# Scaling the probabilities of one attention step on GpSimd instead of VectorE

### Which function is being tuned?

```python
def memory_attention(qm, mk, mv):
    scale = 1.0 / math.sqrt(qm.shape[-1])
    sc = jnp.einsum('bshd,bmhd->bhsm', qm, mk).astype(jnp.float32) * scale
    p = jax.nn.softmax(sc, axis=-1)
    out = jnp.einsum('bhsm,bmhd->bshd', p.astype(mv.dtype), mv)
    return out.reshape(qm.shape[0], qm.shape[1], D_MEM)
```

### What was edited?

In the double step VectorE stops after the reciprocal. GpSimd waits for it, multiplies the two halves of the unit (128x256 each) by the inverse sums, and signals TensorE. GpSimd's program now takes the eight units in order, with the copies of the first pair's queries after the third unit and those of its keys after the eighth; the copies of the other five pairs keep their order.

```diff
@@ VectorE, normalize(s, u) @@
                 dve.wait_ge(exp_done, s.at(u + 1, 8))
                 if double(s):
                     dve.reciprocal(inv_sum[:, 2 * u:2 * u + 2], row_sum[:, 2 * u:2 * u + 2]).then_inc(inv_done, 1)
-                    dve.wait_ge(inv_done, s.at(u + 1, 8))
-                    for head in range(2):
-                        part = probs[:, u % 2, head * M:(head + 1) * M]
-                        last = dve.tensor_scalar(part, part, inv_sum[:, 2 * u + head:2 * u + head + 1], None, ALU.mult)
-                    last.then_inc(probs_ready, 1)
                     return
@@ GpSimd @@
-            def copy_heads(pair):
+            def copy_queries(pair):
...
+            def copy_keys(pair):
...
+            def normalize(u):
+
+                pool.wait_ge(inv_done, Pos(STEP_B).at(u + 1, 8))
+                for head in range(2):
+                    part = probs[:, u % 2, head * M:(head + 1) * M]
+                    last = pool.tensor_scalar(part, part, inv_sum[:, 2 * u + head:2 * u + head + 1], None, ALU.mult)
+                last.then_inc(probs_ready, 1)
+                if u in (2, 7):
+                    pool.wait_ge(probs_ready, Pos(STEP_B).at(u + 1, 8))
+
             for n in range(2):
                 layer_norm(n)
-            for pair in range(PAIRS):
-                copy_heads(pair)
+            for u in range(8):
+                normalize(u)
+                if u == 2:
+                    copy_queries(0)
+            copy_keys(0)
+            for pair in range(1, PAIRS):
+                copy_queries(pair)
+                copy_keys(pair)
             layer_norm(2)
```

More of the change, by code:

```diff
@@ L2114, in copy_heads @@
                     pool.wait_ge(q_copied, 2 * pair + head + 1)
+            def copy_keys(pair):
+                c = pair % 2
                 for head in range(2):
```

### Where does the old version spend its time?

How to read it: one execution, slowest core, us unless ns; L and a number is a source line. 1 busy time by engine, 2 the same in 40 slices (tenths; PEclk the granted TensorE clock), 3 DMA queues, 4 the chain that set the end, 5 groups by cost and what they waited for, 6 DMA issues and landing times.

```text
span 1196.9 us, 16755 instructions
## 1 busy us (share of the span) xinstructions
PE 1158.1 (97%) x5888; PEld 973.6 (81%) x5888; DVE 630.4 (53%) x1032; ACT 491.4 (41%) x852; POOL 130.7 (11%) x156
## 2 busy tenths in 40 slices
PE   6999999999999999999999999999999999999997
PEld 6777788888888888789878888878888888888886
DVE  5377666645332445345578777866544322444226
ACT  5245536634211334223675555635534121343220
POOL 4100035100000000023400001035200000000000
PEclk9999999999999999999999999999999999999999
DMA  6522132333323333332312222123233333332332
GB/s 211 146 72 68 53 104 73 88 97 96 106 88 105 88 96 97 102 89 73 89 36 54 71 66 58 53 69 90 90 88 105 94 99 90 87 105 88 106 106 88
DMA packets 185591, 107.22 MB, mean 90 GB/s; under 512 B 4483, under 2 KB 180163, under 8 KB 185541
## 3 DMA queue, kind: packets, MB, share of 16 engines
q1 hardware_dynamic: 180112, 99.36, 28.6%
q10 hardware_dynamic: 5428, 7.18, 1.8%
HBM read 104.43 MB, written 2.10 MB: 89 GB/s over the span
## 4 chain that ended last, share of the span: by engine, by line
PE 75%; ACT 4%; DVE 4%; issue 3%; POOL 1%; DMA 0%; DVEq 0%; ACTq 0%; POOLq 0%; SPq 0%
PE proj L516 60%; PE pv L516 3%; PE sc L516 2%; PE proj L855 2%; PE pv L855 2%; PE tr L855 2%; PE sc L855 2%; PE tr L563 1%; DVE w_lo L1474 1%; ACT w_hi L1076 1%; ACT x L1245 1%; ACT x_hi L1247 1%; POOL total L2069 0%; DVE split_lo L1474 0%; POOL total L2079 0%
## 5 line engine op out<-in xcount | busy, mean ns | idle before, releaser
L1474 DVE TENSOR_TENSOR w_lo<-w_raw,w_hi 128x1024 fp32r<-128x1024 f32 x173 | 217.7, 1259 | 170.9 <-ACT w_hi L1076 122.8
L516 PE MATMUL proj<-x_hi,w_hi 128*128 128x512 f32 (+1 forms) x768 | 299.7, 391 | 5.3 <-DVE w_lo L1474 3.1
L516 PE MATMUL proj<-x_hi,w_lo 128*128 128x512 f32 (+1 forms) x768 | 294.9, 385 | 0.0
L516 PE MATMUL proj<-x_lo,w_hi 128*128 128x512 f32 (+1 forms) x768 | 289.2, 384 | 0.0
L1076 ACT CAST w_hi<-w_raw 128x1024 fp32r<-128x1024 f32 x160 | 166.9, 1044 | 170.9 <-PE proj L516 166.9
L516 PEld LDWEIGHTS proj<-x_hi,w_hi 128*128 128x128 f32 x768 | 145.5, 189 | 32.6 <-DVE w_lo L1474 5.0
L516 PEld LDWEIGHTS proj<-x_hi,w_lo 128*128 128x128 f32 x768 | 145.3, 189 | 29.2
L516 PEld LDWEIGHTS proj<-x_lo,w_hi 128*128 128x128 f32 x768 | 142.5, 189 | 25.5
L516 PE MATMUL proj<-h_hi,w_hi 128*128 128x512 f32 (+1 forms) x384 | 146.4, 381 | 2.5 <-DVE w_lo L1474 2.5
L516 PE MATMUL proj<-h_hi,w_lo 128*128 128x512 f32 (+1 forms) x384 | 146.0, 380 | 0.0
L516 PE MATMUL proj<-h_lo,w_hi 128*128 128x512 f32 (+1 forms) x384 | 146.0, 380 | 0.0
(11 more groups left out here) (351 smaller groups left out, 1799.5 us busy)
## 6 DMA issues: line engine op xcount, KB each, us to landing
w_raw<-in_w_up SPq DMA_DIRECT2D x64, 512.0 KB, 4.0
w_raw<-in_w_down SPq DMA_DIRECT2D x64, 512.0 KB, 3.6
w_raw<-in_w_o SPq DMA_DIRECT2D x16, 512.0 KB, 3.6
w_raw<-in_a_w_in SPq DMA_DIRECT2D x14, 512.0 KB, 3.8
w_raw<-in_kv_w SPq DMA_DIRECT2D x12, 512.0 KB, 3.8
w_raw<-in_mem_w_kv SPq DMA_DIRECT2D x8, 512.0 KB, 4.8
w_raw<-in_b_w_q SPq DMA_DIRECT2D x8, 512.0 KB, 3.7
x_nat<-in_x ACTq DMA_DIRECT2D x2, 1024.0 KB, 11.8
```

The lines of the kernel that those rows point to most:

```text
L516: last = pe.matmul(target, lhs, rhs, start=start and n == 0, stop=stop and n == len(terms) - 1)
L1474: return dve.tensor_tensor(target, whole, hi.bitcast(F32), ALU.subtract)
```

### How fast was the old version?

| what | before |
|---|---|
| time, median of 3 runs | 1198.44 us (1198.07 to 1199.6) |
| profiled execution: time, span | 1198.67 us, 1196.9 us |
| TensorE (PE) matmul busy | 1158.1 us, 97% |
| VectorE (DVE) busy | 630.4 us, 53% |
| ScalarE (ACT) busy | 491.4 us, 41% |
| GpSimd (POOL) busy | 130.7 us, 11% |

### What did the forecast say?

TensorE, busy 97% of the span, was taken as the bound: at most 0.8 us from shorter waits, less 0.1 to 0.3 us at the first wait, about 0.5 us gained. Predicted 1198.0 us, within 1196.8 to 1199.8 us.

### Did it help?

The edit hardly moved the run time (+0.13%).

The kernel became slightly slower: 1200.49 us, median of 20 runs (1198.89 to 1202.86), against 1199.42 us, median of 20 runs of the kernel before (1196.39 to 1200.01). The medians lie 1.07 us apart; the ratio over all runs is 1.0013 with a 95% interval of 1.0007 to 1.0019, which is 1.6 us (0.8 to 2.3 us).

The account below looks back on a forecast made before the run.

Parts of the forecast that it names:

- The price of a multiplication: GpSimd in the double step: 0.3 to 0.45 us for each multiplication of 256 columns, 0.6 to 0.9 us for the pair.
- the rival: GpSimd multiplication costs its subtraction's 808 ns, pair 1.6 us, ending at about 1200.5 us; slower by over 0.2% given 0.07.
- the first wait: TensorE's 1.99 us before the first unit's transposes in the double step; forecast to grow by 0.1 to 0.3 us.
- VectorE's relief: 4.9 us of multiplications leave VectorE over eight units; waits of 0.28 and 0.56 us nearly vanish, 0.8 us at most.
- The units taken to be ready: Double step: the other units' transposes were said to find their probabilities ready already; no cost given.
- The order of GpSimd's program: Key copies move later, but the next step's scores start some 10 us after them; no cost given.
- The side: Whole kernel: about 0.5 us gained; faster by over 0.2% given 0.05, within 0.2% 0.88, slower by over 0.2% 0.07.

### Why was the prediction wrong?

**The main cause.** GpSimd's multiplication takes 926 ns for 128x256 float32, 1.83 us for the pair of a unit where VectorE needed 0.61 us, and in three of the eight units TensorE has nothing else to do while it waits for them. There its waits grew by 1.40, 0.95 and 0.81 us, while about 0.6 us of other idle time went away. The double step, from the second unit's scores to the next step's first scores, took 35.30 instead of 33.09 us. With half of the multiplications left out, the same hand-over in every unit and the same order of GpSimd's program, it took 32.70 us, at the same mean clock of 0.95.

**The price of a multiplication: the step that failed.** The forecast took 0.3 to 0.45 us for each multiplication and 0.6 to 0.9 us for the pair, scaled from GpSimd's cast of 64x512, which took 619 ns, and so 0.1 to 0.3 us more before the first unit's transposes. Measured were 926 ns, two to three times the price, and 1.40 us more wait: 1.2 us for the longer pair and 0.15 us for handing the unit from VectorE to GpSimd, which the forecast had at nothing. The cast's price for each column did not carry over. The nearest row by shape, the subtraction of 128x256 at 808 ns, was read too but given only to the rival; it came closer and was still too low. With a constant in place of the inverse sums the multiplication took 849 ns, so the operand explains 77 ns of it; what the rest is made of was not isolated.

**The rival.** The forecast's strongest way to the other side said that the pair would take 1.6 us, the first wait grow by 1.0 us, the last units come late by about as much, and the kernel end at about 1200.5 us. That mechanism is what happened, at 1.83, 1.40 and 0.95 with 0.81 us. It deserved the most weight: its price came from the row of the same shape and engine. That the median is 1200.49 us is partly luck: the rival's 2.0 us stood on 1198.44 us, the median of three runs of before, and left out the 0.8 us that VectorE's relief was to give back. With 20 runs the median of before is 1199.42 us, and the growth is 1.07 us by the medians and 1.6 us by the ratio.

**The units taken to be ready.** The forecast said that the other units' transposes find their probabilities ready. In before the matmuls hardly waited there, but the fifth and the eighth unit had nothing to spare. Multiplications and weight loads of the transposes in before:

```profile
616.18 0.62 DVE L1544 TENSOR_SCALAR probs<-probs,inv_sum 128x256 f32<-128x256 f32 x2
616.85 0.53 PEld L563 LDWEIGHTS tr<-ident,probs 128*128 128x128 f32 x4
...
624.42 0.62 DVE L1544 TENSOR_SCALAR probs<-probs,inv_sum 128x256 f32<-128x256 f32 x2
625.09 0.42 PEld L563 LDWEIGHTS tr<-ident,probs 128*128 128x128 f32 x4 [0.45 <-DVE probs L1544]
```

The fifth unit's multiplications ended at 616.80 us and the first weight load of its transposes began at 616.85; the eighth's ended at 625.04, and the load at 625.09 had already waited for them. A pair of 1.83 us showed there as waits of 0.95 and 0.81 us, a single multiplication of 0.93 us in each unit left the matmuls no wait over 0.04 us. With GpSimd multiplying only in the four units that had slack, the step took 32.03 us and the kernel 0.9991 of before (0.9982 to 1.0000).

**What VectorE's relief is worth.** The forecast gave at most 0.8 us for it, from the waits of 0.28 us for a weight's low part and of 0.56 us before the sixth unit's transposes. Of the first only 0.07 us were idle time of the matmuls; the 0.28 us were the weight load's. Both waits vanished, 0.63 us against 4.9 us of work taken away, but in the kernel after that does not show what the relief is worth, for TensorE came to both places later: the weight's low part itself was begun 0.9 us later behind the first landmark than in before (14.05 against 13.14 us), and the first wait alone had held TensorE back 1.40 us. The relief shows in two executions at a granted clock of 1.00: with GpSimd multiplying in four units VectorE was busy for 24.44 us of the step, with VectorE multiplying in all of them and GpSimd's program in the same order for 26.94 us, and the step took 32.03 and 33.03 us. So 2.50 us of VectorE's work were worth 1.00 us. That TensorE is the bound held: behind the step its work stayed 1.92 us late.

**The order of GpSimd's program.** The forecast gave the later key copies no cost. Right: with the order changed alone the kernel took 1.0002 of before (0.9993 to 1.0012), and the step 33.03 us.

**The side.** Slower by 0.13% stays within the 0.2% that was given 0.88, but the sign (0.5 us gained) and the range, which ended at 1199.8 us, were wrong. The range held the price taken from the cast and not the one from the subtraction. Of the 2.49 us between 1198.0 and 1200.49 us, 0.98 us lie in the basis: the median of before is 1198.44 us over three runs and 1199.42 us over twenty. The other 1.51 us are the 0.44 us forecast as a gain and the 1.07 us by which the medians grew.

### What carries over to other kernels?

Before work goes to another engine, price it there from a row of the same operation and shape, or else count the dearest near row as likely, and not the cheapest. Read from the timeline, for each instance, how long the result lay ready before it was used: move those instances whose slack is longer than the difference of the prices, and leave the ones that are awaited where they are. Work saved on an engine beside the path is worth only the waits that it causes: here 1.00 us for 2.50 us of VectorE's work in the kernel with four units moved. And read a wait from the matmuls and not from the weight loads, which run ahead of them: one of 0.28 us before a weight load was one of 0.07 us before its matmul.

### What did the hardware show that was not expected?

A tensor-by-scalar multiplication of 128x256 float32 on GpSimd took 922 to 928 ns in all 16 instances, more than the subtraction of two tensors of that width (809 ns); on VectorE it took 345 to 354 ns. The Trainium skill, page "GPSIMD Engine Reference", section "Engine selection", calls GpSimd about twice as slow for two inputs and near line rate for one; here the multiplication, one tensor by a column of scalars, took 2.6 times as long as on VectorE, and 849 ns even by a constant, so the measurement decides.

VectorE and GpSimd did not hold each other up where they could be seen to overlap. In after VectorE made a weight's low part from 614.87 us while GpSimd's multiplications of 613.28 to 615.11 us still ran:

```profile
614.87 1.23 DVE L1474 TENSOR_TENSOR w_lo<-w_raw,w_hi 128x1024 fp32r<-128x1024 f32 x1
```

It took 1.23 us, as it did at 614.25 us in before with GpSimd idle, and GpSimd's multiplications kept their 922 to 928 ns. The Trainium skill, page "SBUF — State Buffer", section "Who interferes with whom", says that a VectorE instruction with two SBUF inputs contends with a GpSimd instruction that reads SBUF, and calls the ports they share an exclusive lock; this overlap of 0.24 us shows nothing of it.

TensorE's wait of 1.99 us before the first unit's transposes was followed in one execution by a stretch at the low level of its clock, 1.2 of 2.4 GHz (granted 0.61 from 605 to 609 us in before), and in two others by none (1.00 with only GpSimd's order changed, and with GpSimd multiplying in four units). It mattered little to the step: with the low clock the matmuls were busy for 30.45 us of it and idle for 2.64 us, without it, with GpSimd's order changed, for 28.89 and 4.14 us, because TensorE then waited 1.57 us for the weight's low part; the step took 33.09 and 33.03 us. Over the 20 runs of after the time went with the mean granted clock: the six runs at 0.997 took 1198.89 to 1199.49 us, the two at 0.991 took 1202.81 and 1202.86 us.
